# First norms spread over the first gate and up tiles, and the start of each DeltaNet head reordered, in an eight-core diffusion backbone layer

### What does this kernel compute?

```python
# per layer (DEPTH = 1), for context tokens (cond = c_ctx) and latent tokens (cond = c):
m = silu(cond) @ ada_w + ada_b                 # 9 vectors: shift, scale, gate x 3
x = x + 0.5 * g1 * swiglu(rmsnorm(x) * (1 + sc1) + sh1)
u = rmsnorm(x) * (1 + sc2) + sh2 ; P = u @ w_in
yA = (B * conv3(C * x_a)) @ conv_out_w
q, k, v = silu(conv3(qkv)); q, k = l2norm(q), l2norm(k)
# each head, each direction, chunks of 64: T = I + strict_lower(beta k k^T * decay), solved for u and w,
# then a scan over chunks: v_new = u - w S; o = q S + A v_new; S = S * g_last + k_dec^T v_new
yB = (rmsnorm_head(o_fwd + o_bwd) * silu(z)) @ dn_out_w
x = x + g2 * ((sigmoid(gA) * yA + sigmoid(gB) * yB) @ w_o)
x = x + 0.5 * g3 * swiglu(rmsnorm(x) * (1 + sc3) + sh3)
y = rmsnorm(x)                                  # latent tokens had a 2D sin-cos embedding added first
```

### What does the change do?

In the first gate and up tiles: the order of units is six s, six p, two more s, two more p, eight o; squares of x go into the buffer of u instead of two scratch tiles, so that ScalarE no longer waits for TensorE's sums; sums of p come after unit 3 and of o after unit 9; x is scaled by the root on VectorE, and the modulation is split between ScalarE (even tiles) and VectorE (odd tiles); squares, embedding and modulation of o are spread over units 5 to 14. The transfers of p and o are two each instead of eight, and start after the first, and after the third gate and up tile has landed. In each head: ScalarE copies T0 ahead of the root, VectorE copies T1, C1 goes from VectorE to ScalarE, the root has a buffer of its own and is used at the start of the next head, two one-element operations place the table loads, GpSimd does eight of the sixteen tiles of I - Y and of the first R^T, and H1 comes after the turn of R^T.

```diff
-UNITS = [[(seg, ft) for seg in SEGS[l] for ft in range(n)] + [(seg, ft) for ft in range(n, NFT) for seg in SEGS[l]] for l, n in ((0, ALONE), (1, 3))]
+UNITS = [[("s", ft) for ft in range(6)] + [("p", ft) for ft in range(6)] + [("s", 6), ("s", 7), ("p", 6), ("p", 7)] + [("o", ft) for ft in range(8)]
+         + [(seg, ft) for ft in range(8, NFT) for seg in SEGS[0]],
+         [(seg, ft) for seg in SEGS[1] for ft in range(3)] + [(seg, ft) for ft in range(3, NFT) for seg in SEGS[1]]]
...
+        scra = sb("scra", [128, 2 * T], F32)
+        scr = [scra[:, i * T:(i + 1) * T] for i in range(2)]
+        cx, cv, rso = (scra[:, i * TF:(i + 1) * TF] for i in range(3))
...
# TensorE
-                e.matmul(sum_bank(k, seg)[:, 0:WIDE[seg]], lhsT=onesb, rhs=scrb[j % 2][:, c], ...
+                e.matmul(sum_bank(k, seg)[:, 0:WIDE[seg]], lhsT=onesb, rhs=u_of(j, seg), ...
                 gu_unit(0, n)
-                if n == ALONE - 2:
+                if n == 3:
                     for j in range(NT):
                         norm_sum(0, "p", j)
-                elif n == 2 * ALONE - 2:
+                elif n == 9:
                     for j in range(NT):
                         norm_sum(0, "o", j)
...
                     for s in range(8 * d, 8 * d + 8):
-                        q.wait_ge(*ya_dve.at((h, dir_of(s), "rt")))
+                        q.wait_ge(*y_pool.at((h, "rt")))
+                        q.wait_ge(*ya_dve.at((h, "rt")))
                         i = e.transpose(... RT[:, s, :], identb)
...
                         fill(h, "H0")
-                        fill(h, "H1")
                 first_r(h)
+                fill(h, "H1")
                 fill(h, "H2")
...
# ScalarE
-                if j >= 2:
-                    q.wait_ge(*nmm.at((k, j - 2, seg)))
-                e.activation(out=scrb[j % 2][:, c], in_=xT[:, j, c], func=AF.Square).then_inc(*nsq.up((k, j, seg)))
+                e.activation(out=u_of(j, seg), in_=xT[:, j, c], func=AF.Square).then_inc(*nsq.up((k, j, seg)))
...
                 gate(0, n)
-                if n == ALONE - 3:
+                if n == 2:
                     for j in range(NT):
                         square(0, "p", j)
+                elif n == 3:
                     rstd_of(0, "p")
-                elif n == ALONE - 1:
-                    for j in range(NT):
-                        apply(0, "p", j)
-                elif n == 2 * ALONE - 3:
-                    for j in range(NT):
-                        square(0, "o", j)
-                    rstd_of(0, "o")
-                elif n == 2 * ALONE - 1:
-                    for j in range(NT):
-                        apply(0, "o", j)
+                elif n == 4:
+                    apply_first("p", range(0, NT, 2))
+                elif 6 <= n < 10:
+                    square(0, "o", 2 * n - 12)
+                    square(0, "o", 2 * n - 11)
+                    if n == 9:
+                        rstd_of(0, "o")
+                elif 11 <= n < 15:
+                    apply_first("o", (2 * n - 22,))
...
+                if name == "C1":
+                    ...
+                    e.activation(out=cx[:, 384:768], in_=b[:, 0:384], func=AF.Identity).then_inc(*f_act.up(key))
+                    return
...
+            def set_of(func):
+                e.activation(out=spare, in_=onec, func=func)
...
-                e.activation(out=scr[0][:, 0:TF], in_=ps, func=AF.Exp, scale=-0.5).then_inc(*ho_act.up((h, "rs")))
+                e.activation(out=rso, in_=ps, func=AF.Exp, scale=-0.5).then_inc(*ho_act.up((h, "rs")))
 
             for h in range(H):
                 fill(h, "T0")
-                fill(h, "T1")
                 if h == 0:
                     v_out(5)
+                if h > 1:
+                    out_rs(h - 2)
                 for g in range(2):
                     exponent(h, g, "y")
                     if h == 0:
                         v_out(6 + g)
                     exponent(h, g, "a")
+                    if g == 0:
+                        fill(h, "C1")
                 fill(h, "H0")
+                first_r(h)
                 fill(h, "H1")
-                first_r(h)
+                fill(h, "H2")
+                set_of(AF.Silu)
                 for lv in range(1, 7):
-                    if lv == 1:
-                        fill(h, "H2")
...
                 u_out(h)
+                set_of(AF.Ln)
                 w_out(h)
-                if h > 0:
-                    out_rs(h - 1)
+            out_rs(6)
...
# VectorE, first tiles (the p and o normed() calls and place_rows go out of their old places)
+                if n == 3:
+                    scale_first("p", range(NT))
+                    apply_first("p", range(1, NT, 2))
+                elif 5 <= n < 9:
+                    place_rows(2 * n - 10, "o")
+                    place_rows(2 * n - 9, "o")
+                elif 10 <= n < 14:
+                    scale_first("o", (2 * n - 20, 2 * n - 19))
+                    apply_first("o", (2 * n - 19,))
...
+            def scale_first(seg, js):
+                q.wait_ge(*rs.at((0, seg)))
+                for j in js:
+                    if seg != "s":
+                        q.wait_ge(*(u_odd if j % 2 else u_done).at((0, j, "s" if seg == "p" else "p")))
+                    e.tensor_tensor(out=xn[:, j, 0:WIDE[seg]], in0=xT[:, j, SPAN[seg]], in1=rstd[:, SPAN[seg]], op=ALU.mult).then_inc(*na.up((0, j, seg)))
+
+            def apply_first(seg, js):
+                w = cond_of(seg)
+                for j in js:
+                    q.wait_ge(*na.at((0, j, seg)))
+                    e.tensor_scalar(out=u_of(j, seg), in0=xn[:, j, 0:WIDE[seg]], scalar1=modx[:, j, w:w + 1], scalar2=mod[:, j, w:w + 1], op0=ALU.mult, op1=ALU.add).then_inc(*u_odd.up((0, j, seg)))
...
# VectorE, heads
+                if name == "T1":
+                    ...
+                    e.tensor_copy(out=ktok[:, 640:1280], in_=b.bitcast(BF16)[:, 0:640]).then_inc(*f_dve.up(key))
+                    return
...
-                for d in range(2):
-                    s0, s1 = ((0, 6), (6, 16))[d]
-                    e.tensor_tensor(out=RT[:, s0:s1, :], in0=Yh[:, s0:s1, :], in1=over(merge[1 - d][0], s1 - s0), op=ALU.mult).then_inc(*ya_dve.up((h, d, "rt")))
+                for s0, s1 in ((0, 2), (6, 8), (12, 16)):
+                    i = e.tensor_tensor(out=RT[:, s0:s1, :], in0=Yh[:, s0:s1, :], in1=over(merge[1 - dir_of(s0)][0], s1 - s0), op=ALU.mult)
+                i.then_inc(*ya_dve.up((h, "rt")))
...
             for h in range(H):
+                fill(h, "T1")
+                fill(h, "C0")
+                if h > 1:
+                    out_norm(h - 2)
                 for g in range(2):
-                    if g:
-                        fill(h, "C1")
                     y_and_a(h, g, "y")
                     if h > 0:
                         scan_v(h - 1, g)
                     if not g:
-                        fill(h, "C0")
                         fill(h, "X0")
                         y_and_a(h, g, "a")
-                        y_hat(h, g)
                     else:
-                        y_hat(h, g)
+                        y_hat(h)
                         first_rt(h)
...
                 w_out(h)
-                if h > 0:
-                    out_norm(h - 1)
+            out_norm(6)
...
# GpSimd, in each head
+                for b in range(2):
+                    s0 = 2 + 6 * b
+                    q.wait_ge(*ya_dve.at((h, b, 0, "y")))
+                    e.tensor_tensor(out=Yh[:, s0:s0 + 4, :], in0=over(identb, 4), in1=Yh[:, s0:s0 + 4, :], op=ALU.subtract).then_inc(*y_pool.up((h, b)))
+                for b in range(2):
+                    ...
+                    i = e.tensor_tensor(out=RT[:, s0:s0 + 4, :], in0=Yh[:, s0:s0 + 4, :], in1=over(merge[1 - b][0], 4), op=ALU.mult)
+                i.then_inc(*y_pool.up((h, "rt")))
...
# the queue of x's transfers
-                for j in range(NT):
-                    e.dma_start(out=xT[:, j, SPAN[seg]], in_=x_in[j * 128:(j + 1) * 128, SPAN[seg]]).then_inc(*ld_x[seg][j].up(0, 16))
+                for j in (0, 4):
+                    e.dma_start(out=xT[:, j:j + 4, SPAN[seg]], in_=x_in[j * 128:(j + 4) * 128, SPAN[seg]].rearrange("(a p) t -> p a t", p=128)).then_inc(*ld_x[seg][j].up(0, 16))
...
-            x_part("s")
-            q.wait_ge(*w_in_slot[3].at(3))
+            for j in range(NT):
+                e.dma_start(out=xT[:, j, SPAN["s"]], in_=x_in[j * 128:(j + 1) * 128, SPAN["s"]]).then_inc(*ld_x["s"][j].up(0, 16))
+            q.wait_ge(*loaded(("gu", 0, 0)))
             x_part("p")
-            q.wait_ge(*loaded(("gu", 0, 0)))
+            q.wait_ge(*loaded(("gu", 0, 2)))
             x_part("o")
```

More of the change, by code:

```diff
@@ L25 @@
 COUNTS = {}
-ALONE = 6
 SPAN = {"p": slice(0, 256), "s": slice(256, 768), "o": slice(768, 1280)}
@@ L115, in build_nc @@
         rstd = sb("rstd", [128, T], F32)
```

(70 more changed lines are left out.)

37 lines of the change are left out of this document (20 added, 17 removed).

### What did one profiled run look like?

One profiled execution on the slowest core, in us unless ns is written; L12 is line 12 of the kernel. 1 busy time (PEld: TensorE's weight loads), 2 busy tenths in 40 slices (PEclk: granted clock), 3 DMA queues, 4 the chain that ended last, 5 costly groups with the idle time before them and its releaser, 6 DMA issues.

```text
span 1199.9 us, 23865 instructions; the slowest of 8 cores (1190.6 to 1199.9 us)
## 1 busy us (share of the span) xinstructions
PE 1026.9 (86%) x8750; PEld 617.3 (51%) x8750; DVE 584.7 (49%) x1150; ACT 528.2 (44%) x920; POOL 115.9 (10%) x260
## 2 busy tenths in 40 slices
PE   1477999999999898677879788887979799999997
PEld 0234555554654554345547465554646455665546
DVE  4224211211233787545868587676858465222114
ACT  3245111111234888565657475665748115211112
POOL 2000001000001000012112030211202000100000
PEclk9987999999999999878999799889979999999999
DMA  9960849952114610053250513415041974798002
GB/s 165 175 151 1 139 89 156 161 97 47 46 61 73 106 37 1 1 78 55 47 95 18 94 36 75 77 34 98 13 79 28 168 184 78 140 170 156 1 1 105
DMA packets 31888, 100.03 MB, mean 83 GB/s; under 512 B 5984, under 2 KB 15808, under 8 KB 24224
## 3 DMA queue, kind: packets, MB, share of 16 engines
q0 software_dynamic: 15840, 79.90, 39.4%
q1 hardware_dynamic: 15936, 18.62, 4.9%
HBM read 168.56 MB, written 9.44 MB: 148 GB/s over the span
## 4 chain that ended last, share of the span: by engine, by line
PE 65%; DVE 10%; ACT 9%; issue 8%; DMA 6%; DVEq 0%; SPq 0%; ACTq 0%; POOL 0%; POOLq 0%
PE ps L431 24%; PE ps L452 13%; PE ps L621 9%; DMA t_xT<-xT 3%; DMA t_ring<-w_ada 2%; PE ps L410 2%; PE ps L509 2%; PE ps L826 2%; ACT t_xT L1104 1%; DVE t_scr L1362 1%; PE ps L687 1%; PE ps L872 1%; PE ps L697 1%; PE ps L705 1%; DVE t_xT L1438 1%
## 5 line engine op out<-in xcount | busy, mean ns | idle before, releaser
L431 PE MATMUL ps<-t_uF,t_ring 128*128 128x256 bf16 (+1 forms) x1408 | 241.4, 333 | 8.4 <-DMA t_ring<-w_gu 5.1
L431 PEld LDWEIGHTS ps<-t_uF,t_ring 128*128 128x128 bf16 x1408 | 139.9, 100 | 108.2 <-issue 17.0
L1259 DVE TENSOR_TENSOR t_arena<-t_scrb,ps 128x512 bf16<-128x512 bf16 (+1 forms) x110 | 63.8, 581 | 262.6 <-PE ps L431 232.7
L621 PE MATMUL ps<-t_uF,t_ring 128*128 128x384 bf16 x736 | 153.6, 358 | 31.8 <-ACT t_arena L1050 25.9
L935 ACT ACTIVATE t_scrb<-ps 128x512 bf16<-128x512 f32 (+1 forms) x110 | 56.0, 512 | 235.0 <-PE ps L431 234.9
L452 PE MATMUL ps<-t_arena 128*128 128x512 bf16 (+1 forms) x682 | 120.2, 334 | 0.0
L891 ACT ACTIVATE t_scrb<-t_xT 128x512 bf16<-128x512 f32 (+1 forms) x80 | 42.5, 541 | 172.4 <-DVE t_xT L1227 150.6
L621 PEld LDWEIGHTS ps<-t_uF,t_ring 128*128 128x128 bf16 x736 | 71.8, 105 | 84.7 <-issue 54.1
L1104 ACT ACTIVATE t_xT<-ps 128x384 bf16<-128x384 f32 (+2 forms) x264 | 97.0, 470 | 40.2 <-PE ps L697 32.0
L1227 DVE SCALAR_TENSOR_TENSOR t_xT<-ps,t_modx,t_xT 128x512 f32<-128x512 f32 (+1 forms) x56 | 35.6, 636 | 131.1 <-PE ps L452 120.7
L452 PEld LDWEIGHTS ps<-t_arena 128*128 128x128 bf16 x682 | 66.7, 98 | 50.2
(11 more groups left out here) (229 smaller groups left out, 1500.3 us busy)
## 6 DMA issues: line engine op xcount, KB each, us to landing
t_ring<-w_gu POOLq DMA_DIRECT2D x22, 1024.0 KB, 12.4
t_ring<-w_ada POOLq DMA_DIRECT2D x17, 1024.0 KB, 13.6
t_arena<-w_down POOLq DMA_DIRECT2D x13, 704.0 KB, 16.2
t_ring<-w_cxab POOLq DMA_DIRECT2D x8, 1024.0 KB, 16.8
t_ring<-w_qkv POOLq DMA_DIRECT2D x6, 1024.0 KB, 9.8
t_xT<-xT SPq DMA_DIRECT2D x16, 256.0 KB, 12.7
t_ring<-w_zg POOLq DMA_DIRECT2D x8, 512.0 KB, 6.7
x_s<-t_xT SPq DMA_DIRECT2D x8, 384.0 KB, 2.3
```

What stands on the lines that cost most here:

```text
L431: i = e.matmul(ps[:, m * 512:m * 512 + WIDE[seg]], lhsT=r[:, o:o + 128], rhs=u_of(c, seg), start=(c == 0), stop=(c == 7))
L621: m_ = e.matmul(b[:, 0:384], lhsT=r[:, part * 1024 + c * 128:part * 1024 + (c + 1) * 128], rhs=uF[:, c, cols], start=(c == 0), stop=(c == 7))
L1259: e.tensor_tensor(out=hTs[l][:, ft, SPAN[seg]], in0=scrb[ft % 2][:, SPAN[seg]], in1=gu_pair(l, n)[:, 512:512 + WIDE[seg]], op=ALU.mult).th ...
```

### How long did it take before?

| | before |
|---|---|
| median of 3 runs | 1198.71 us (1198.39 to 1199.27) |
| the profiled execution's own time | 1201.45 us |
| its span (slowest core) | 1199.9 us |
| spans of the 8 cores | 1190.6 to 1199.9 us |
| mean granted TensorE clock | 0.945 on the slowest core |
| TensorE busy | 1026.9 us, 86% |
| VectorE, ScalarE, GpSimd busy | 584.7, 528.2, 115.9 us |
| chain that ended last | TensorE 65%, VectorE 10%, ScalarE 9%, issue 8%, DMA 6% |

### Did it help?

New time over old: 0.9644, so faster.

The kernel takes 1155.72 us (median of 4 runs, 1154.57 to 1157.91) against 1198.57 us before: a ratio of 0.9644, 95% interval 0.9627 to 0.966. It is 42.9 us faster. The profiled execution took 1157.91 us, with a span of 1156.4 us on its slowest core; there the mean granted clock rose from 0.945 to 0.954, and TensorE is busy for 1008.5 us instead of 1026.9. Some executions of any of these kernels take longer, with the cores of one die at a lower granted clock, and no time or ratio here counts them, which leaves three or four executions of each kernel and two of the last experiment's.

What follows compares the result with a forecast made beforehand. It took two stretches to be held by TensorE's waits and the half clock after them. First gate and up tiles 15 us, seven heads 37 us, other norms next to nothing: 52 us saved, to 1147 us, range 1126 to 1176.

Steps and rivals of the forecast that it cites:

- its term: First gate and up tiles: reordering hides the norms of p and o behind other units; 15 us saved.
- x's p columns would land near 73 us: First gate and up tiles: p columns leave near 50 us, pass packet for packet with weights, still land near 73 us.
- TensorE's stop: First gate and up tiles: TensorE stops after four s units, at 64 us, for some 10 us.
- 5 to 6 us a head, 37 us for seven: Heads: shorter chains cut idle and half clock, about 12 us of a 53.7 us head, by 5 to 6 us.
- the two stretches: First gate and up tiles, and heads: in both TensorE waits, then runs at half clock; 52 us saved in sum.
- the new waits that were foreseen: Heads: waits of 1 to 1.5 us stay for turned k's copy and the second Gram product, with some half clock.
- one price: Heads: turned k ahead of the root, moved table load and GpSimd's I - Y blocks together save 5 to 6 us each.
- The other side: First part gains nothing as p lands late; GpSimd delays heads' first turns of R: 1204 us; slower given 0.04.

Runs made afterwards that it cites:

- the last experiment: The changed kernel with the root put back ahead of turned k and the two placed table loads removed, the rest kept: 1181.5 us.

### Why was the prediction right, and where its sum went wrong?

The kernel went from 1198.6 to 1155.7 us; the forecast was 1147 us within 1126 to 1176. The gain has two causes. In the first gate and up tiles the norms of two column groups, for which TensorE used to wait, now run beside its matmuls (19 us: with this part alone the kernel took 1179.5 us, 0.9839 of the kernel before beside it). In the heads ScalarE's copy of turned k no longer stands behind a table load and a norm root (25 us: with both put back in front, and the rest of the change kept, the kernel took 1181.5 us, and heads 2 to 6 took 52.67 us each on average, as before, instead of 48.47). These two come to 44 where 42.9 were gained, so the rest of the change comes to about nothing in sum.

That the time came within 9 us of the forecast is partly luck: the first part gained 4 us more than its term, the heads 13.5 us less than theirs.

**First part: right in its mechanism, under-sized.** The forecast was that x's p columns would land near 73 us although they are sent later, as their small packets take turns with the weight queue's large ones. ScalarE could start on their two halves at 73.3 and 75.2 us. Sent as before, some six microseconds sooner, the last of them landed near 74 us, and the kernel took 1157.1 us, no different. From 62 to 68 us the queue of x moved 166 packets and 0.17 MB beside the weights' 161 packets and 0.84 MB; only when the weight queue runs dry, near 70 us, does x get the engines. The Trainium skill's "DMA: Bandwidth & Descriptors", section "Queues, rings and completion order", says that each engine goes round the queues that have work, one packet at a time; the counts of the profile, 166 beside 161, agree. So TensorE's stop was foreseen, at 64 us for some 10 us; it came at 66 us and lasted 7.6, plus 0.6. The gain was forecast as 15 us and measured as 16.3 us at the end of the reordered units, 18.6 at the start of head 0, and 19.3 in the kernel with this part alone. The waits ahead of p and o units were only part of it. Before, the granted clock fell to 0.50 (1.2 GHz) four times between 70 and 120 us, each time behind a stretch in which TensorE waited; after, it fell once. By the clock of windows of 5 us, about 24 us stood at 0.50 before and 10 after. An estimate from that: the clock gave back at most 7 of the 16.3 us, as half of the difference of 14 us.

**Heads: the step that failed is the term "5 to 6 us a head, 37 us for seven".** The heads gave 23.5 us (the whole change against its first part alone). Two things were wrong in it.

First, the count. The wait of 3.8 us was taken for each of seven heads. It stands where the root of an earlier head is taken ahead of turned k, and that is in six: of eight heads the first two have none. The trace of before said so, had all the starts been read: head 1 took 48.60 us and heads 2 to 6 took 52.67 us on average. After, head 1 takes 48.24 us and the others 48.47.

Second, the size. The price was read from head 3, which took 53.7 us before, with a granted clock of 0.87 and so about 14 us at 0.50. Head 5 was like it, and these two did gain 5.3 and 5.5 us. Heads 2, 4 and 6 had the same wait, but a granted clock of 0.93, about 7 us at 0.50, and took only 51.6 to 52.2 us; they gained 2.5, 4.0 and 3.8 us. The mean is 4.2 us, and six times 4.2 is 25.

Nor did the half clock go for the most part, as the prediction had it for the two stretches at 2.72 us a fill. In the stretch up to the first turn of R it went: that stretch takes 15.5 us instead of 21.6, and the fill behind turned k 1.46 us instead of 2.72. From there to the next head it grew, from some 4.5 to 6.6 us at 0.50 by the granted clock, and that stretch takes 33.0 us instead of 31.1. H1's matmuls and copy moved from the one into the other, and Z0 now waits 1.18 us for the copy of H1 and runs at half clock. With H1 put back ahead of the turn the kernel took 1150.9 us, 5.5 us less. That isn't what the forecast lacks, though: heads 2 to 6 gained only 0.5 us each by it, and some 6 us a head still stood at half clock, on other work.

Of the new waits that were foreseen, the one for the copy of turned k came (1.38 us, forecast 1 to 1.5); the one for the second Gram product was not seen in heads 2 to 6.

**What each piece was worth.** The prediction gave one price for the order of turned k, the table load and GpSimd's share together. GpSimd's share is worth 3.5 us (1160.8 us without it). The two copies moved between ScalarE and VectorE are worth nothing that can be seen (1154.9 us without). The placed table loads are worth 1.3 us by themselves, within the noise (1157.7 us without), the root's order 12.9 us by itself (1170.5 us without), and both together 25 us. They don't add, since with both undone the chain in front of turned k is longer than with either: TensorE's wait was 1.38 us with the whole change, 0.83 us with only the loads unplaced, 3.04 us with the root in front, 3.79 us with root and load in front. The load takes 1.28 us here each time; the Trainium skill's "ScalarE: Activation LUTs", section "What ACT_TABLE_LOAD costs", has about 1283 ns for it, and the trace agrees. The drain of about 1380 ns that the same sentence adds to each switch doesn't show here: the instruction behind the load starts 0.02 us after it, at 638.27 us. With the root behind turned k the load has slack, as ScalarE idles 1.4 us ahead of the exponents.

**The other side didn't come.** It was feared that GpSimd would finish late and hold the first turn of R. It is slow, 2.26 us for two operations that took VectorE 0.75, but it ended 4 us ahead of the turn, which waits 0.90 us for VectorE.

Why load and root together cost 25 us where the waits for turned k differ by 2.4 us in six heads, 14.5 us in all, can be read from heads 2 to 6. With both in front each takes 4.2 us more, 2.5 us of it idle and 1.7 us in the same matmuls, which run slower: in head 3 the granted clock is near 0.50 from 644 to 648 us and again from 661 to 668 us; with the whole change it is so once, from 655 to 662. What stays open is the share of the clock as a cause of its own, as no run here kept the waits and changed the clock, and why heads 3 and 5 of the kernel before stood twice as long at half clock as heads 2, 4 and 6 behind the same wait.

### What carries over to other kernels?

Order the queue of an engine that serves two chains by who waits: a copy of 0.7 us that TensorE needs goes ahead of a root of 1.7 us whose user comes later, and a table load goes where the engine has slack. Count the places where a wait really stands before multiplying by the number of loop turns, and take the price from several turns: one head read here was one of the two dearest. When a transfer must land early, look at what else is queued in bytes and packets: sending it six microseconds sooner beside a full weight queue brought nothing.

### What did the runs show of the hardware?

- A short wait can cost more than itself, and not always as much: in the kernel before, with 3.83 us of idle TensorE in head 3 the granted clock was 0.50 from 664 us, near the end of the wait, to 671 us, and eight matmuls took 2.72 us instead of 1.46; with 3.84 us in head 4 it was so for some 3.5 us. Waits of 1.38 and 0.90 us at the start of a head had no such stretch behind them. The waits of 0.25 and 0.90 us, both within 2 us ahead of the first turn of R, had one of 6.8 us; it began 0.9 us before the third wait, of 1.18 us.
- Two queues share the engines by packets, not by bytes: 166 packets with 0.17 MB passed beside 161 packets with 0.84 MB. With the weight queue empty the queue of x moved 1.85 MB in six microseconds.
- GpSimd takes 1.13 us for a 128x512 bf16 operation on two operands that VectorE does in 0.38.
